# Squared q and k norms summed by one-hot weights into four column groups of one PSUM bank

### Which function is being tuned?

```python
def l2norm(t):
    tf = t.astype(F32)
    return tf * lax.rsqrt(jnp.sum(tf * tf, axis=-1, keepdims=True) + EPS)
...
    qkv = jax.nn.silu(conv)
    q, k, v = split_cols(qkv, (B_QK, B_QK, B_V))
    q = l2norm(q.reshape(bsz, L, B_HEADS, B_DK)) * (B_DK ** -0.5)
    k = l2norm(k.reshape(bsz, L, B_HEADS, B_DK))
...
    m = jnp.where(strict, jnp.einsum('nbhik,nbhjk->nbhij', kb, kc) * decay, 0.0)
```

### What does the change do?

The weights and the moving operand change places. `head_pick` is zero but for one column of ones, and a window of 32 of its columns is a one-hot weight that puts the sum of a head's squares into one of 32 PSUM rows. The four chunks go to rows 0, 32, 64 and 96; the eight heads of k, then of q, are accumulated in one bank each. After the eighth head VectorE copies the bank's 128 x 128 values to `l2_sums`, and an event `l2_turn` transposes them on TensorE and copies eight columns of each chunk to `ln_n`. `l2` now holds PSUM unit 3 throughout; `kk` and `l2_turn` use unit 2. The second `kk` of each pair is moved half a tile later, and the first `ln` event from after the second part of tile 66 to after the first part of tile 67.

```diff
-    put(66, ("ln", 0))
+    after[67, 0] += [("l2_turn", 0), ("ln", 0)]
...
-        put(69 + 2 * c, ("kk", 2 * c), ("kk", 2 * c + 1))
+        put(69 + 2 * c, ("kk", 2 * c))
+        after.setdefault((70 + 2 * c, 0), []).append(("kk", 2 * c + 1))
...
-    put(74, ("ln", 1))
+    put(74, ("l2_turn", 1), ("ln", 1))
...
-SESSION = ("s_score", "s_value", "r_mm")
+SESSION = ("s_score", "s_value", "l2", "r_mm")
...
-ON_TWO = ("ba", "ba_turn", "cumsum", "p_score", "p_turn", "p_value", "rows", "sd_bcast", "sd_outer")
-EITHER = ("kk", "kq", "s_norm", "sd_state", "sd_cols", "sd_ktok", "sd_utok") + CHAIN
+ON_TWO = ("ba", "ba_turn", "cumsum", "l2_turn", "kk", "p_score", "p_turn", "p_value", "rows", "sd_bcast", "sd_outer")
+EITHER = ("kq", "s_norm", "sd_state", "sd_cols", "sd_ktok", "sd_utok") + CHAIN
...
                 elif e == "l2":
+                    t = ev[1]
+                    if t == 0:
+                        side_l = begin(key(ev))
+                        pe.wait_ge(pick_ready, 2)
+                    pe.wait_ge(l2_sq, t + 1)
+                    w, i = t // NH, SLOT[t] % NH
+                    for c in range(NCH):
+                        last = mm(side_l[32 * c:32 * c + 32, w, 0:CH], head_pick[:, NH - 1 - i:NH + 31 - i],
+                                  l2sq[t % 2][:, c * CH:(c + 1) * CH], start=(t % NH == 0), stop=(t % NH == NH - 1),
+                                  skip_group_check=True)
+                    last.then_inc(l2_mm, 1)
+                elif e == "l2_turn":
                     side = begin(ev)
-                    t = ev[1]
-                    pe.wait_ge(l2_sq, t + 1)
-                    for c in range(NCH):
-                        last = mm(side[:, 0, c:c + 1], l2sq[t % 2][:, c * CH:(c + 1) * CH], const("ones")[:, 0:1],
-                                  start=True, stop=True)
-                    last.then_inc(side_mm, 1)
+                    pe.wait_ge(l2_out, ev[1] + 1)
+                    nc.tensor.transpose(side[:, 0, 0:128], l2_sums[:, ev[1], :], const("ident")).then_inc(side_mm, 1)
...
-                    freed(act, ("l2", NH * (w + 1) - 1))
+                    freed(act, ("l2_turn", w))
...
-                                mmed(pool, ("l2", t - 3))
+                                pool.wait_ge(l2_mm, t - 2)
...
-                elif e == "l2":
+                elif e == "l2" and ev[1] % NH == NH - 1:
+                    w = ev[1] // NH
+                    dve.wait_ge(l2_mm, NH * (w + 1))
+                    dve.wait_ge(out_mem, 32)
+                    ins = copy(l2_sums[:, w, :], pp[3][:, w, 0:128]).then_inc(l2_out, 1)
+                    if w:
+                        dve.wait_ge(l2_out, 2)
+                        nc.vector.memset(small[:, 0, 3:4], 0.0).then_inc(side_free[3], 1)
+                elif e == "l2_turn":
                     mmed(dve, ev)
-                    copy(ln_n[:, :, SLOT[ev[1]]], pp[3][:, 0, 0:NCH]).then_inc(side_free[3], 1)
+                    at = NH * (1 - ev[1])
+                    copy(ln_n[:, :, at:at + NH],
+                         pp[UNIT[ev]][:, 0, 0:128].rearrange("p (c n) -> p c n", c=NCH)[:, :, 0:NH])\
+                        .then_inc(side_free[UNIT[ev]], 1)
```

More of the change, by code:

```diff
@@ L298, in build_step @@
         at = 0
-        for name, n in [("FIX", 3488), ("RA", 24 * T), ("M", 8 * T), ("ZG", 8 * T), ("HT", 16 * T),
+        for name, n in [("FIX", 3520), ("RA", 24 * T), ("M", 8 * T), ("ZG", 8 * T), ("HT", 16 * T),
                         ("CQ", 8 * T), ("MKV", 4096), ("RAW", 10240), ("X", 2048)]:
@@ L313, in fixed @@
             fix[0] += n
-            assert fix[0] <= 3488, fix[0]
+            assert fix[0] <= 3520, fix[0]
             return t
@@ L349, in build_step @@
         n_rounds = fixed("n_rounds", [1, 8], I32)
+        head_pick = fixed("head_pick", [128, 40])
         def const(name, rows=128):
@@ L406, in build_step @@
         inv_s = place("inv_s", [128, 256], "MKV", 3072)
+        l2_sums = place("l2_sums", [128, 2, 128], "MKV", 3072)
         s_sq = place("s_sq", [128, 2 * NH, NS], "MKV", 3328)
@@ L534, in build_step @@
         l2_sq, ln_step, s_sq_ready = sem("l2_sq"), sem("ln_step"), sem("s_sq_ready")
+        pick_ready, l2_mm, l2_out = sem("pick_ready"), sem("l2_mm"), sem("l2_out")
         rows_split, rows_exp = sem("rows_split"), sem("rows_exp")
@@ L1832, in _ @@
                     else:
-                        mmed(act, ("l2", 2 * NH - 1))
+                        act.wait_ge(l2_mm, 2 * NH)
                     fn(sd_raw[:].rearrange("p (a n) -> p a n", a=2), pp[UNIT[ev]][:], ACT.Copy).then_inc(side_free[UNIT[ev]], 1)
@@ L1958, in _ @@
                     nc.gpsimd.memset(zero_y[:], 0.0).then_inc(y_zero, 16)
+                    nc.gpsimd.memset(head_pick[:], 0.0).then_inc(pick_ready, 1)
+                    pool.wait_ge(pick_ready, 1)
+                    nc.gpsimd.memset(head_pick[:, NH - 1:NH], 1.0).then_inc(pick_ready, 1)
                 elif e == "a_turn" and ev[1] == 0:
@@ L2003, in _ @@
                     pool.wait_ge(convs_silu, 2)
-                    mmed(pool, ("l2", 2 * NH - 1))
+                    pool.wait_ge(l2_mm, 2 * NH)
                     nc.gpsimd.memset(t_up[0][:], 0.0).then_inc(t_zero, 1)
```

### What does the profiler show before the change?

How to read it: one execution, slowest core, us unless ns; L and a number is a source line. 1 busy time by engine, 2 the same in 40 slices (tenths; PEclk the granted TensorE clock), 3 DMA queues, 4 the chain that set the end, 5 groups by cost and what they waited for, 6 DMA issues and landing times.

```text
span 1331.9 us, 23584 instructions
## 1 busy us (share of the span) xinstructions
PE 1258.3 (94%) x10186; PEld 982.4 (74%) x10186; DVE 488.4 (37%) x830; ACT 424.4 (32%) x730; POOL 202.0 (15%) x263
## 2 busy tenths in 40 slices
PE   5999999999999999989999896999999999999997
PEld 4999998788999999879999896644444454444443
DVE  5342343433345656463444776311111111111113
ACT  5532225343243557354456553001000010110004
POOL 1360000000122211710111054001000000100003
PEclk9999999999999999999999998999999999999998
DMA  5235338533161233432113249999999999999996
GB/s 230 94 96 169 121 127 335 204 127 118 73 231 68 92 102 99 143 104 88 57 40 112 96 168 366 418 386 430 429 430 432 402 425 431 430 429 432 431 404 179
DMA packets 68234, 317.92 MB, mean 239 GB/s; under 512 B 30111, under 2 KB 38687, under 8 KB 45489
## 3 DMA queue, kind: packets, MB, share of 16 engines
q1 hardware_dynamic: 65849, 312.80, 60.1%
q0 software_dynamic: 2304, 3.94, 0.8%
HBM read 296.07 MB, written 25.10 MB: 241 GB/s over the span
## 4 chain that ended last, share of the span: by engine, by line
PE 32%; DMA 16%; DVE 4%; ACT 2%; issue 2%; POOL 0%; SPq 0%; DVEq 0%; POOLq 0%; ACTq 0%
PE pp L1170 15%; DMA e_up<-in_w_up 14%; PE pp L992 6%; PE pp L1159 4%; PE pp L1042 2%; DMA yt<-y_rows 2%; PE pp L1103 1%; PE pp L1087 1%; PE pp L1047 1%; PE pp L1102 0%; DVE inv_s L585 0%; DVE inv L592 0%; DVE s_ring L2521 0%; DVE s_ring L2527 0%; PE pp L1125 0%
## 5 line engine op out<-in xcount | busy, mean ns | idle before, releaser
L992 PE MATMUL pp<-ht_h,w_h 128*128 128x260 f32 x1248 | 261.1, 290 | 0.7 <-DVE w_l L2135 0.7
L992 PE MATMUL pp<-ht_h,w_l 128*128 128x260 f32 x1248 | 251.5, 283 | 0.0
L992 PE MATMUL pp<-ht_l,w_h 128*128 128x260 f32 x1248 | 251.3, 283 | 0.0
L992 PEld LDWEIGHTS pp<-ht_h,w_h 128*128 128x128 f32 x1248 | 192.6, 189 | 5.0 <-issue 3.6
L992 PEld LDWEIGHTS pp<-ht_l,w_h 128*128 128x128 f32 x1248 | 192.6, 189 | 0.0
L992 PEld LDWEIGHTS pp<-ht_h,w_l 128*128 128x128 f32 x1248 | 192.6, 189 | 0.0
L2135 DVE TENSOR_TENSOR w_l<-raw,w_h 128x2048 fp32r<-128x2048 f32 x52 | 122.6, 2358 | 100.8 <-ACT w_h L1568 100.8
L1170 PE MATMUL pp<-e_up,xt 128*64 128x512 f32 x512 | 113.1, 594 | 11.9 <-DMA e_up<-in_w_up 11.9
L1159 PE MATMUL pp<-sel,h2p 104*128 104x128 bf16 x1920 | 114.8, 221 | 2.6 <-DVE sel L2593 2.6
L1568 ACT ACTIVATE w_h<-raw 128x2048 fp32r<-128x2048 f32 x52 | 99.6, 1916 | 47.4 <-PE pp L992 43.4
L1170 PE MATMUL pp<-e_gate,xt 128*64 128x512 f32 x512 | 112.6, 592 | 1.4 <-DVE xt L2640 1.4
(11 more groups left out here) (445 smaller groups left out, 1684.7 us busy)
## 6 DMA issues: line engine op xcount, KB each, us to landing
e_down<-in_w_down SPq DMA_DIRECT2D x30, 2048.0 KB, 21.8
e_gate<-in_w_gate SPq DMA_DIRECT2D x15, 4096.0 KB, 18.9
e_up<-in_w_up SPq DMA_DIRECT2D x14, 4096.0 KB, 21.8
raw<-in_w_blk SPq DMA_DIRECT2D x52, 1024.0 KB, 5.3
kv_ring<-in_cache_k SPq DMA_DIRECT2D x8, 1024.0 KB, 6.8
kv_ring<-in_cache_v SPq DMA_DIRECT2D x8, 1024.0 KB, 4.9
s_ring<-in_state_gdn SPq DMA_DIRECT2D x16, 512.0 KB, 5.1
e_up<-in_w_up SPq DMA_DIRECT2D x3, 2048.0 KB, 17.3
```

The lines of the kernel that those rows point to most:

```text
L992: last = mm(dst, w_[:, k, cs], x_[:, k, ts], start=(k == 0 and q == 0), stop=(k == KD - 1 and q == 2))
```

### What were the times without the change?

| what | value |
|---|---|
| median of three runs | 1329.7 us |
| span of the profiled execution | 1331.9 us |
| TensorE matmuls busy | 1258.3 us, 94% |
| TensorE weight loads busy | 982.4 us, 74% |
| VectorE busy | 488.4 us, 37% |
| ScalarE busy | 424.4 us, 32% |
| GpSimd busy | 202.0 us, 15% |
| read from HBM | 296.07 MB |

### What was predicted before the run?

TensorE, never pausing between 400 and 470 us, was taken as the bound: 8.0 + 1.4 - 6.7 = 2.7 us saved, perhaps some 1 us more, from 1329.7 to 1326.2 us, range 1320.5 to 1332.0.

### What happened to the run time?

The kernel needs nearly the same time, 0.33% more.

The changed kernel takes 1335.66 us, the median of 11 runs (1331.31 to 1340.04), beside 1330.25 us for the kernel before in the same comparison (11 runs, 1327.14 to 1334.48). The ratio is 1.0033 with a 95% interval of 1.0020 to 1.0046: slower by some 4.4 us by the ratio (the two medians lie 5.4 us apart), where 1326.2 us was forecast and 1332.0 us was the upper end. The profiled execution has a span of 1335.5 us, of a run of 1337.33 us.

A forecast was written before the change was run, and what follows sets the result against it.

The forecast's parts named there:

- saving in the norm events: TensorE, sixteen norm events: each falls from 0.81 us to 0.3 us, saving 0.5 us an event, 8.0 us in all.
- The named way to be slower: Norm events: four column groups do not overlap, an event stays near 0.8 us, time 1335 us; slower had chance 0.17.
- The waits: TensorE, at the second kk of the four pairs and the second transpose: new waits of 6.7 us together.
- 2.2 us at the last kk: Last kk pair: first unit released at 527.22 us, second due at 524.9, a TensorE stall of 2.2 us.
- 1.8 us at the three other pairs: Three earlier kk pairs sharing one PSUM unit: about 0.6 us of stall each, 1.8 us.
- 2.7 us at the second transpose: Second transpose: its copy on VectorE stands behind the split ending at 517.18 us, about 2.7 us of wait.
- the wait that follows at 534 us: TensorE wait at 534 us, set by VectorE: may swallow part of the late stalls, some 1 us more gained.
- a wait was priced at its own length: TensorE sum: the new waits were subtracted as 6.7 us, with no term for the clock.
- waits gone: Norm matmuls (L1392): three waits of 0.48 us for the square's PSUM bank leave, 1.4 us.

### Why was the prediction wrong?

The forecast was 1326.2 us, faster; the change is slower by 0.33%, some 4.4 us. The main cause is that TensorE falls to its lower clock behind two waits that the change makes, which costs some 3 us; with idle matmuls, whose result is unused, put into these waits the loss is gone (1330.84 us, ratio 0.9999). The two other differences from the forecast are a saving in the norm events that was forecast 2.5 us too large, and some 2 us because the change moves the expert weights' buffers off the addresses where they were loaded fastest. With clock and addresses mended, the last kk (one of the k-times-k products) on the other PSUM unit, and the wait at the sample broadcast filled as well, the kernel takes 1325.88 us, a ratio of 0.9959 (0.9944 to 0.9973) to the kernel before.

**The saving in the norm events: right in kind, too large.** The prediction took 0.3 us for eight passes of 128 columns in four column groups, and 0.5 us saved an event, 8.0 us in all. The four groups do overlap, but a tile with its event went from 6.66 to 6.32 us: 0.34 us, 5.5 us in all. The prediction scaled passes of 512 columns by their length and allowed too little for going in and out of so short a burst: from its first matmul to the next tile the event takes 0.36 us where 0.3 was allowed, and from the pair before it to its first matmul pass 0.34 us in place of 0.25, which was put at nothing. The named way to be slower, that the groups do not overlap, did not happen; that its time, 1335 us, is near the measured one is chance.

**The waits: right in sum, in part by luck.** The prediction had 2.2 us at the last kk, 1.8 us at the three other pairs, 2.7 us at the second transpose, 6.7 us together. The trace has 2.2, 1.4 and 3.2 us, 6.8 us together. For the transpose it named the copy of the sums behind the weights' split; that copy ended at 509.9 us, and the transpose went on waiting until the scaling of a kk, next in VectorE's order, released their common PSUM unit at 510.75. And with the kk part of the change alone the last kk waited 4.3 us and the three others not at all, so that the single terms fit only with all waits in place. It also expected some 1 us back at the wait that follows at 534 us; 0.8 us came back.

**The step that failed: a wait was priced at its own length.** Behind the wait of 3.2 us and behind that of 2.2 us TensorE ran at 1.2 GHz in place of 2.4 for about 3 us each: pairs of matmuls start every 0.43 us there in place of every 0.24. The prediction put nothing for this. Two profiles with the same waits, one of the change with the low clock and one of the change with its buffers back in place and without it, start the inverse at 540.1 and 537.0 us, so the two stretches cost some 3.1 us. Without the low clock the inverse starts 137.2 us after the first norm event, ahead of the 138.5 us of the kernel before: with its waits alone the change would have won 1.3 us up to there. With idle matmuls in the waits, which let nothing start earlier, the kernel took 1330.84 us, ratio 0.9999 (0.9987 to 1.0011), against the change's 1.0033. That is 4.5 us; 3.1 us are seen in the trace ahead of the inverse, and the rest is within the two intervals. Over all runs the mean of the granted clock is 0.982 for the change (twice, 23 runs), 0.986 with the idle matmuls (12 runs) and 0.985 to 0.987 for the kernel before. The Trainium skill, page "TensorE: Matmul & The Clock Gate", section "What's actually happening", says that this clock has two levels and that its gate answers to how busy TensorE was of late; the traces agree, with 0.24 and 0.43 us a pair. The same section says of the slow matmuls at the start of a kernel that one kernel has different numbers of them from run to run. The traces show the like in the middle of a kernel, with 0.91 from 500 to 520 us in one profile and 1.00 in another with the same wait of 3.2 us.

**The step that was missing: the diff makes a region 32 words longer.** The prediction did not read that line as a cost. It moves every later buffer by 128 bytes a partition, the expert weights' too, and the expert stage is bound by their stream, with the DMA engines full. All five profiles of kernels with the old addresses show 427 GB/s there and 429.9 to 430.5 us from the first to the last expert pair; all nine with shifted ones 425 GB/s and 431.8 to 434.8 us. The kernel before with nothing but the 128 bytes took 1333.08 us in place of 1330.59, ratio 1.0015 (0.9999 to 1.0030); the change without them took 1332.64 us in place of 1335.79. By the times neither is settled: the first ratio's interval still holds 1, those of the second pair overlap, and in the runs with the old addresses the granted clock was higher too (0.9870 against 0.9849, 0.9848 against 0.9825). The rates do separate, in 14 profiles out of 14. The expert pairs take 430.1 us in the middle one of the five and 432.0 in that of the nine, so some 2 us of the loss are put down to the addresses. The old ones are multiples of 256 bytes (the first region starts at byte 16,512 of a partition and is 13,952 long, 30,464 = 119 x 256), and 64 bytes more were as slow as 128. The Trainium skill, page "DMA: Bandwidth & Descriptors", section "How a descriptor splits into AXI transactions", says that a descriptor which does not start at a multiple of 256 bytes also fetches the bytes from the multiple below its start, which are not used and still cost beats of the transfer. It speaks of what is read; here the side that is written moved, so no run shows that this rule is at work. A shift by exactly 256 bytes was not tried, since the memory has room for only 46 words more, so that the multiple of 256 is the cause stays likely, not shown.

**The sum, drawn again.** Events -5.5, waits gone -1.4, new waits +6.8, given back at the sample broadcast -0.8, low clock +3.1, stream about +2: +4.2 us, where 4.4 were measured.

**Why the waits were hard to remove.** The kk part of the change alone, without the new norm sums, took 1335.38 us, ratio 1.0034 (1.0018 to 1.0049): what had alternated between two PSUM units now queues on one. With the second transpose half a tile later the ratio was 1.0046 (1.0026 to 1.0066), with it two tiles later, the event behind it one tile later and the last kk on the other unit 1.0049 (1.0031 to 1.0068): each time a short copy, 0.17 us in the first case, stood later in VectorE's order, and the next user of the unit waited 3 to 4 us for it. Of the moves that kept TensorE idle in its waits only another unit for the last kk helped by itself, 1331.84 us, ratio 1.0011 (0.9998 to 1.0025).

### What carries over to other kernels?

Price a new wait of TensorE by its length and by the clock behind it: here 5.4 us of waits cost 3.1 us more in the executions where the clock fell, and idle matmuls in the wait took that away. When a PSUM unit is held until an engine that works through a fixed order gets to its copy (0.17 us of copy held TensorE for 3.9 us here), moving the consumer later can make things worse; look for a free unit first. And when a diff grows a buffer at the front of memory, look at what lies behind it: here 128 bytes cost the weight stream 0.5%, and with the same 40 words at the back the stream kept its 427 GB/s.

### What was not expected of the hardware?

TensorE's clock answered to the same wait differently: a wait of 3.2 us was followed by 1.2 GHz in two profiles of the change and in the one with the last kk apart, and by 2.4 GHz in the profile with the buffers back in place. Shorter waits were followed by the lower clock too: one of 1.4 us by a granted clock of 0.82 with the last kk apart, and one of 1.8 us by 0.89 and 0.76 in one of four profiles with the norms of the kernel before. Single runs of one kernel lie 7 to 9 us apart (for the change 1331.31 us, with a mean clock of 0.986, to 1340.04 us, with 0.978), and the differences of 3 to 4 us here were read from some dozen runs of each kernel. And a weight stream with all DMA engines full, at 427 GB/s, lost 2 GB/s to buffers that start 64 or 128 bytes further on.
